# Eleven places for expert weights, a smaller descriptor scratch, and places at multiples of 256 bytes

## The edit

The kernel is built with a descriptor scratch of 4,096 bytes per partition, so that all tiles begin 12,288 bytes lower. An `Arena` steps by 256 bytes; those that keep 64 are followed by a rounding up to 256 where TensorE's operands come next. The constants lose 192 columns (the rotary tables are loaded later, by a transfer of their own), two small tiles shrink to their use, `H2T` holds two token tiles and no longer four, and the product of gate and up is written over the SiLU's result (`hids` is gone). An eleventh place, `ringy3`, is added, and the order of the places and the waits of their first loads change.

```diff
-    def __init__(self, start, end):
-        self.at, self.end = (start + 63) // 64 * 64, end
+    def __init__(self, start, end, step=256):
+        self.at, self.end, self.step = (start + step - 1) // step * step, end, step
...
-    PM = Arena(low, high)
+    PM = Arena((low + 255) // 256 * 256, high, 64)
...
-    H2 = over("H2", [128, NT, D], F32, work0 + 57344)
-    H2T = over("H2T", [128, 8, S], F32, work0 + 32768)
-    WX = Arena(work0 + 49152, work0 + 57344)
+    H2T = over("H2T", [128, 2, 8, 128], F32, work0 + 35328)
+    WX = Arena(work0 + 43520, work0 + 51712)
+    H2 = over("H2", [128, NT, D], F32, work0 + 51712)
...
-    slots = [slots[i] for i in (0, 2, 3, 1)] + ring
-    slots += [over(f"ringy{i}", [128, 4096], F32, work0 + 37248 + i * 16384) for i in range(3)]
-    slot_names = ["ringx0", "ringx2", "ringx3", "ringx1", "ring0", "ring1", "ring2", "ringy0", "ringy1", "ringy2"]
+    ry = [over(f"ringy{i}", [128, 4096], F32, work0 + 35328 + i * 16384) for i in range(4)]
+    slots = [ry[3], rx[0], rx[2], rx[3], rx[1], ring[0], ry[2], ring[1], ring[2], ry[0], ry[1]]
+    NS = len(slots)
...
             sp_chunk(i)
+            if i == 31:
+                sp.wait_ge(*at("spill", 256))
+                sp_moe(0)
...
-        for m in range(10):
-            if m == 0:
+        for m in range(1, NS):
+            if m == 1:
                 sp.wait_ge(*at("proj", 96))
-            if m == 3:
+            if m == 4:
                 sp.wait_ge(*at("proj", 112))
-            if 4 <= m < 7:
-                sp.wait_ge(*mix_used(33 + m - 4))
-            if m == 7:
+            if m == 6:
+                sp.wait_ge(*at("mt", 8))
+            if m in (7, 8):
+                sp.wait_ge(*mix_used(34 + m - 7))
+            if m == 9:
                 sp.wait_ge(*at("lg", 4))
                 sp.wait_ge(*at("h2", 4))
-            if m == 8:
+            if m == 10:
                 sp.wait_ge(*at("h2d", 128))
-            if m == 9:
-                sp.wait_ge(*at("gx0", 16))
             sp_moe(m)
...
-        for m in range(10, len(moe)):
-            sp.wait_ge(*moe_used(m - 10))
+        for m in range(NS, len(moe)):
+            sp.wait_ge(*moe_used(m - NS))
...
-            hid = hids[e % 2][:, :].rearrange("p (n j) -> p n j", j=2)
+            hid = sgs[e % 2][:, :].rearrange("p (n j) -> p n j", j=2)
...
                 if e >= 2:
-                    a.wait_ge(*at("e_hd", e - 1))
+                    a.wait_ge(*at("e_hT", e - 1))
                 a.activation(sgs[e % 2][:, :], banks[2 + e % 2][:, 0:256], ACT.Silu).then_inc(s["e_sg"], 1)
...
-                if e >= 2:
-                    v.wait_ge(*at("e_hT", e - 1))
-                v.tensor_tensor(hids[e % 2][:, :], banks[4 + e % 2][:, 0:256], sgs[e % 2][:, :], MUL).then_inc(s["e_hd"], 1)
+                v.tensor_tensor(sgs[e % 2][:, :], banks[4 + e % 2][:, 0:256], sgs[e % 2][:, :], MUL).then_inc(s["e_hd"], 1)
...
+        g.dma_start(ropes[:, :, :, :].rearrange("p a b c -> p (a b c)"), t["consts"][:, ncc:ncc + 128]).then_inc(s["mla"], 16)
...
-    nc = bacc.Bacc("TRN2", target_bir_lowering=False, num_devices=1)
+    nc = bacc.Bacc("TRN2", target_bir_lowering=False, num_devices=1, dynamic_dma_scratch_size=4096)
```

More of the change, by code:

```diff
@@ L48 @@
     ("ident", 128), ("mhalf", 8), ("invf", 1), ("tri", 128), ("gt", 128), ("lt", 128), ("ones", 128),
-    ("causal", 512), ("iota64", 64), ("iota128", 128), ("iota8m", 8), ("aid", 8), ("ovid", 16), ("jcol", 1), ("caps", 8), ("iota64x2", 128),
-    ("rcos", 64), ("rsin", 64),
+    ("causal", 512), ("iota128", 128), ("iota8m", 8), ("aid", 8), ("ovid", 16), ("jcol", 1), ("caps", 8), ("iota64x2", 128),
 ]
@@ L63, in constants @@
     at, n = const_cols()
-    c = np.zeros((128, n), np.float32)
+    c = np.zeros((128, n + 128), np.float32)
     p = np.arange(128)
@@ L77, in constants @@
     put("causal", np.where(dist >= 0, 0.0, -BIG))
-    put("iota64", np.arange(64))
     put("iota128", p)
@@ L92, in constants @@
     ang = np.arange(512, dtype=np.float32)[:, None] * inv2[None, :]
-    put("rcos", np.cos(ang).astype(np.float32).reshape(4, 128, 16).transpose(1, 0, 2).reshape(128, 64))
-    put("rsin", np.sin(ang).astype(np.float32).reshape(4, 128, 16).transpose(1, 0, 2).reshape(128, 64))
+    c[:, n:n + 64] = (np.cos(ang).astype(np.float32).reshape(4, 128, 16).transpose(1, 0, 2).reshape(128, 64))
+    c[:, n + 64:n + 128] = (np.sin(ang).astype(np.float32).reshape(4, 128, 16).transpose(1, 0, 2).reshape(128, 64))
     inv1 = (1.0 / (np.float32(10000.0) ** (np.arange(0, 64, 2, dtype=np.float32) / np.float32(64)))).astype(np.float32)
@@ L123 @@
 class Arena:
-    def __init__(self, start, end):
-        self.at, self.end = (start + 63) // 64 * 64, end
+    def __init__(self, start, end, step=256):
+        self.at, self.end, self.step = (start + step - 1) // step * step, end, step
     def take(self, shape):
         at = self.at
-        self.at = at + (int(np.prod(shape[1:])) * 4 + 63) // 64 * 64
+        self.at = at + (int(np.prod(shape[1:])) * 4 + self.step - 1) // self.step * self.step
         assert self.at <= self.end, (shape, self.at, self.end)
@@ L213 @@
     ("cy1", "xa1", 16), ("cy2", "xa2", 16), ("cy3", "xa3", 16), ("q4", "vT", 8), ("q5", "vv", 8), ("r4", "hT", 8),
-    ("r5", "attA", 8), ("cm", "hth", 8),
[1 row of a table added]
 )
@@ L271, in build @@
     early = cat["tri"][0]
-    region_a = PM.at
+    PM.at = region_a = (PM.at + 255) // 256 * 256
     hTl = sb("hTl", [128, 8, S], F32R)
@@ L283, in build @@
     vcol = sb("vcol", [128, nrow + 128])
-    sc = sb("sc", [128, 512])
-    st = sb("st", [128, 256])
+    sc = sb("sc", [128, sum(n for _, n in SCALARS)])
+    st = sb("st", [128, 112])
     ovn = sb("ovn", [128, 16], I32)
-    work0 = PM.at
-    WK = Arena(work0, high)
+    work0 = (PM.at + 255) // 256 * 256
+    WK = Arena(work0, high, 64)
     cosT = sb("cosT", [128, S], F32, WK)
@@ L324, in build @@
     sms = sbs("bst", 6, [128, 16], WK)
+    WK.at = (WK.at + 255) // 256 * 256
     ats = sbs("bat", 3, [128, NT, 128], WK)
     WT = Arena(WK.at, high)
-    WS = Arena(work0, WK.at)
+    WS = Arena(work0, WK.at, 64)
     bcs = sbs("bc", 3, [128, 4, 128], WS)
@@ L331, in build @@
     dt_, da, sp1, sp2, sp3 = sbs("dt", 5, [128, NT, 32], WT)
-    aexp = sb("aexp", [128, 32], F32, WT)
     ecum, etail, etot = sbs("ec", 3, [128, NT, 32], WT)
     cums, cumr = sbs("cum", 2, [128, 128], WT)
+    aexp = sb("aexp", [128, 32], F32, WT)
     us = sbs("u", 2, [128, 520], WT)
@@ L372, in build @@
     rows_ = sb("rows", [128, EB], I32, WR)
-    wts = sb("wts", [128, NT, 2], F32, WR)
-    work1 = WR.at
+    wts = over("wts", [128, NT, 2], F32, work0 + 16384 + 320)
+    work1 = work0 + 16896
     L = sb("L", [128, NT, 72], F32, WR)
@@ L388, in build @@
     ybuf = nc.dram_tensor("ybuf", (2 * S, D), F32, kind="Internal").ap()
-    slots = [sb(f"ringx{i}", [128, 4096], F32, RA) for i in range(4)]
-    slots = [slots[i] for i in (0, 2, 3, 1)] + ring
-    slots += [over(f"ringy{i}", [128, 4096], F32, work0 + 37248 + i * 16384) for i in range(3)]
-    slot_names = ["ringx0", "ringx2", "ringx3", "ringx1", "ring0", "ring1", "ring2", "ringy0", "ringy1", "ringy2"]
-    WE = Arena(work1, work0 + 37248)
-    WF = Arena(high - 10240, high)
+    rx = [sb(f"ringx{i}", [128, 4096], F32, RA) for i in range(4)]
+    ry = [over(f"ringy{i}", [128, 4096], F32, work0 + 35328 + i * 16384) for i in range(4)]
+    slots = [ry[3], rx[0], rx[2], rx[3], rx[1], ring[0], ry[2], ring[1], ring[2], ry[0], ry[1]]
+    slot_names = ["ringy3", "ringx0", "ringx2", "ringx3", "ringx1", "ring0", "ringy2", "ring1", "ring2", "ringy0", "ringy1"]
+    NS = len(slots)
+    WE = Arena(work1, work0 + 35328)
+    WF = Arena(high - 10752, high)
     fnrow = sb("fnrow", [128, D], F32, WF)
@@ L399, in build @@
     mrow = sb("mrow", [128, 2, 96], F32, WF)
+    ropes = sb("ropes", [128, 2, NT, 16], F32, WF)
     h2r = h2d.rearrange("t (j c) -> (t j) c", j=2)
@@ L404, in build @@
     sgs = sbs("sg", 2, [128, 256], WE)
-    hids = sbs("hid", 2, [128, 256], WE)
     hidTs = sbs("hidT", 2, [128, 2, 128], WE)
@@ L411, in build @@
     A1 = over("A1", [128, NT, D], F32, region_a)
-    RB = Arena(region_a + 16384, region_a + 65536)
+    RB = Arena(region_a + 16384, region_a + 65536, 64)
     g1_at = RB.take([128, 4096])
@@ L491, in build @@
                                                                   p=128)[:, kk * 4:kk * 4 + 4, :])]))
-    count = {name: 0 for name in slot_names}
+    count = {name: base.get(name, 0) for name in slot_names}
     mix_in, moe_in, late_in = [], [], []
@@ L499, in build @@
     for m in range(len(moe)):
-        count[slot_names[m % 10]] += 16
-        moe_in.append((s[slot_names[m % 10]], count[slot_names[m % 10]]))
+        count[slot_names[m % NS]] += 16
+        moe_in.append((s[slot_names[m % NS]], count[slot_names[m % NS]]))
     for c in range(len(late)):
-        count[slot_names[4 + c % 3]] += 16 * len(late[c][1])
```

(35 more changed lines are left out.)

## The program it belongs to

```python
def hierarchical_moe(h, w_gr, b_gr, w_er, b_er, w_gate, w_up, w_down):
    ...
    g_logits = jnp.matmul(t, w_gr).astype(jnp.float32) + b_gr.astype(jnp.float32)
    g_prob = jax.nn.softmax(g_logits, axis=-1)
    g_sel = jnp.argmax(g_logits, axis=-1)
    ...
    top_v, top_i = lax.top_k(e_sel_logits, MOE_TOP_K)          # 2 of the 8 experts of the group
    weights = g_gate[:, None] * jax.nn.softmax(top_v, axis=-1)
    ...
    def expert_block(args):
        xblk, e = args
        hid = jax.nn.silu(xblk @ w_gate[e]) * (xblk @ w_up[e])
        return hid @ w_down[e]
    ...
    out = jnp.zeros((n_tok, d), jnp.float32).at[buf_tok].add(yb.astype(jnp.float32) * buf_w[:, None])
```

## Baseline

| | |
|---|---|
| median of 3 runs | 2465.08 us (2465.02 to 2465.22) |
| the profiled execution's own time | 2463.1 us |
| its span | 2461.8 us |
| TensorE matmul (PE), busy | 2247.3 us, 91% |
| VectorE (DVE), busy | 936.1 us, 38% |
| ScalarE (ACT), busy | 700.9 us, 28% |
| GpSimd (POOL), busy | 587.6 us, 24% |
| expert weight loads, issue to landing | 45 to 46 us each |
| queue of the sync engine's transfers | 533.72 MB, 54.9% of 16 engines' span |
| queue of GpSimd's transfers | 28.98 MB, 3.5% |
| chain that ended last | PE 59%, DMA 28%, DVE 6%, ACT 3% |

### One profiled run, no edit

How to read it: one execution, slowest core, us unless ns; L and a number is a source line. 1 busy time by engine, 2 the same in 40 slices (tenths; PEclk the granted TensorE clock), 3 DMA queues, 4 the chain that set the end, 5 groups by cost and what they waited for, 6 DMA issues and landing times.

```text
span 2461.8 us, 32513 instructions
## 1 busy us (share of the span) xinstructions
PE 2247.3 (91%) x13122; PEld 1658.3 (67%) x13122; DVE 936.1 (38%) x1817; ACT 700.9 (28%) x1379; POOL 587.6 (24%) x685
## 2 busy tenths in 40 slices
PE   7999999999999989988788888888779998999999
PEld 5776888888888565554444444444447766888887
DVE  5677677776422241110000000000027575542441
ACT  4545556565221010000000000000014475331330
POOL 4443576675100111111111111111114160000000
PEclk9999999999999999999999999999999999999999
DMA  7332243343436489999999999999984212122220
GB/s 188 97 80 71 89 133 108 111 147 129 167 124 249 161 348 426 427 426 427 426 425 426 427 427 426 426 426 427 428 335 141 87 35 69 69 103 103 103 100 37
DMA packets 149593, 575.46 MB, mean 234 GB/s; under 512 B 14972, under 2 KB 75928, under 8 KB 124736
## 3 DMA queue, kind: packets, MB, share of 16 engines
q1 hardware_dynamic: 127440, 533.72, 54.9%
q0 software_dynamic: 16288, 28.98, 3.5%
q10 hardware_dynamic: 5712, 10.62, 1.5%
HBM read 562.69 MB, written 31.52 MB: 241 GB/s over the span
## 4 chain that ended last, share of the span: by engine, by line
PE 59%; DMA 28%; DVE 6%; ACT 3%; issue 2%; POOL 2%; ACTq 0%; DVEq 0%; POOLq 0%
PE ps L689 14%; PE ps L691 13%; PE ps L690 13%; DMA ringx<-in_w_expert_up 8%; DMA ringx<-in_w_expert_gate 7%; PE ps L1051 6%; DMA ringy<-in_w_expert_gate 4%; PE ps L1081 3%; DMA ringy<-in_w_expert_up 3%; PE ps L953 2%; PE ps L682 2%; DMA ringx<-in_w_expert_down 2%; DMA ring<-in_w_expert_gate 2%; DMA ring<-in_w_expert_up 1%; PE ps L794 1%
## 5 line engine op out<-in xcount | busy, mean ns | idle before, releaser
L2316 DVE TENSOR_TENSOR hid<-ps,sg 128x256 f32<-128x256 f32 x64 | 27.2, 425 | 823.8 <-issue 808.5
L689 PE MATMUL ps<-hTh,hb 128*128 128x512 f32 x576 | 237.6, 412 | 3.0 <-DVE ringr L1887 3.0
L1051 PE MATMUL ps<-ringx,gxT 128*64 128x256 f32 x1664 | 200.3, 392 | 40.9 <-DMA ringx<-in_w_expert_up 26.1
L691 PE MATMUL ps<-hTh,ringr 128*128 128x512 f32 x576 | 226.4, 393 | 0.0
L690 PE MATMUL ps<-hTl,hb 128*128 128x512 f32 x576 | 225.7, 392 | 0.0
L1674 ACT COPY ys<-ps 128x512 f32<-128x512 f32 x64 | 37.5, 585 | 622.4 <-PE ps L1081 622.4
L1051 PEld LDWEIGHTS ps<-ringx,gxT 128*64 128x64 f32 x1664 | 135.1, 135 | 113.9 <-issue 67.4
L2738 POOL DMA_INDIRECT gx<-h2d,rows x64 | 65.5, 1024 | 506.3 <-PE ps L682 437.9
L1887 DVE TENSOR_TENSOR ringr<-ring,hb 128x1024 fp32r<-128x1024 f32 x112 | 147.7, 1320 | 89.8 <-ACT hb L1400 89.0
L1051 PE MATMUL ps<-ring,gxT 128*64 128x256 f32 x1216 | 145.5, 390 | 28.4 <-DMA ring<-in_w_expert_up 17.8
L1051 PE MATMUL ps<-ringy,gxT 128*64 128x256 f32 x1216 | 145.3, 390 | 28.0 <-DMA ringy<-in_w_expert_up 17.5
(11 more groups left out here) (458 smaller groups left out, 4641.6 us busy)
## 6 DMA issues: line engine op xcount, KB each, us to landing
ringx<-in_w_expert_gate SPq DMA_DIRECT2D x26, 2048.0 KB, 45.4
ringx<-in_w_expert_up SPq DMA_DIRECT2D x26, 2048.0 KB, 46.1
ringx<-in_w_expert_down SPq DMA_DIRECT2D x25, 2048.0 KB, 46.0
ring<-in_w_expert_down SPq DMA_DIRECT2D x19, 2048.0 KB, 46.2
ring<-in_w_expert_gate SPq DMA_DIRECT2D x19, 2048.0 KB, 45.6
ring<-in_w_expert_up SPq DMA_DIRECT2D x19, 2048.0 KB, 46.0
ringy<-in_w_expert_down SPq DMA_DIRECT2D x19, 2048.0 KB, 46.1
ringy<-in_w_expert_gate SPq DMA_DIRECT2D x19, 2048.0 KB, 45.5
```

Of the source, the lines that this page charges most:

```text
L689: pe.matmul(o, lh, rh, start=start and n == 0, stop=False)
L691: m = pe.matmul(o, ll, rh, start=False, stop=stop and n == len(ks_) - 1)
L1051: m = pe.matmul(b[c * 64:c * 64 + 64, 0:256].rearrange("p (n j) -> p n j", j=2), gxTs[e % 2][:, k % 4, k // 4 * 64:k // 4 * 64 + 64], w4[: ...
```

## Timing with the edit

The kernel needs nearly the same time, 0.48% less.

The changed kernel takes 2452.82 us (median of 5 runs, 2451.88 to 2453.14) against 2465.02 us before; the ratio is 0.9952, with a 95% interval of 0.9940 to 0.9965. That is 12.2 us less, where 5.2 us were forecast, and outside the stated range.

The account below looks back on a forecast made before the run. The prediction took full DMA engines to bound the kernel from 900 us to 1817 us. It summed 2465.1 - 4.7 = 2460.4 us, less half a microsecond for addresses: 2459.9 us, with 2454.0 to 2463.5 us as the range.

Parts of the forecast that it names:

- the bound: From 900 us to 1817 us the DMA engines are full at 426 GB/s, while TensorE waits for expert weights.
- the worth of the place: Expert loads: one more 2,048 KB load, 4.9 us, goes into the idle gap; the last loads land 4.7 us earlier.
- the restart: At 898.7 us, when loads resume after the first place's use: costs some 0.2 us of the 4.9 us.
- the step on the addresses: Even addresses of places and tiles: priced at little, 0.5 us, with matmuls on ring and ringy at 390 ns each.
- TensorE's own share: Second half's first projections, 398 against 389 ns: 2 to 4 us if the address is the reason; 0.5 us counted.
- The danger that did not come: Spilled quarters or gathers around 890 us land late, an estimated 5 us each, ending at about 2470 us; chance of slower 0.10.

## Looking back

### Why the prediction was wrong

**The main cause of the measured outcome.** Loading the experts' weights sets the time of 918 us of the kernel before, with the DMA engines full. Two changes act there, each for about 5 us. One is the eleventh place: with the place taken out of the changed kernel the stretch grew from 908.7 to 913.2 us, and the ratio to the kernel before from 0.9952 to 0.9972 (intervals 0.9940 to 0.9965 and 0.9961 to 0.9984). The other is that all places now start at a multiple of 256 bytes: seven of the ten had started 128 bytes past one, and their packets of 16 KB took 616 to 617 ns where those to the three others took about 612 ns. With the places of the kernel before aligned, and the descriptor scratch made smaller, which by itself changed nothing, the stretch fell from 918.5 to 913.6 us and the kernel from 2463.97 to 2459.45 us, ratio 0.9981 (0.9971 to 0.9990). The two add up: 4.9 + 4.5 us of the 9.8 us (918.5 - 908.7) between the stretches of the kernel before and the changed one.

**Right: the bound, and the worth of the place.** The prediction said that the DMA engines are full from 900 us to the end of the experts, that one load of 4.9 us moves into an idle gap, that 0.2 us of it are lost at the restart, and that all behind shifts: 4.7 us. Taking the place away measured 4.5 us in the trace and 4.9 us in the ratios. The 0.2 us of the restart was not measured by itself.

**Wrong: the step on the addresses.** The prediction priced the even addresses "at little", 0.5 us. It asked only what an address does to TensorE, compared the matmuls on places of either kind (390 ns each), and took 426 GB/s as given. But a place is read by TensorE and written by DMA, and in that stretch the second sets the time; the destination's address was never priced. The same trace held the answer: it ran both kinds of place side by side, 616 against 612 ns a packet. 4.4 ns on each of an engine's eight packets is 35 ns a load, and the seven places of ten take 135 of 192 loads: 4.8 us. This term, measured as 4.9 us where 0.5 us stood for all that addresses do, makes most of the miss of 7.0 us.

**The mechanism.** With every tile of the changed kernel moved up by 128 bytes, packets took 617.5 ns on average against 612.1 ns, 0.9% more, loads began every 5.051 us and not 5.002 us, and the kernel took 2460.87 us. The Trainium skill, DMA: Bandwidth & Descriptors, section "How a descriptor splits into AXI transactions", says that a descriptor not starting at a multiple of 256 bytes has its first transaction begin at the boundary below, and that the unused bytes cost beats of 32 B. By that, 128 bytes are 4 beats on the 512 of a packet, an estimate of 0.8%; the mean of the packets agrees in size, with 0.9%. The section words it for what a transaction reads, and here the address that moved is the one that is written. The single packets do not look like it: four beats more would lengthen each of them alike, by an estimated 5 ns (4 of 512 on 611 ns), but with all places 128 bytes off 43% still took 611 or 612 ns, as 99% do with all aligned, and 37% took more than 615 ns, up to some 646 ns. So why the address costs time stays open. That the address is the reason was shown, both ways: moving every tile off the multiple brought the long packets to all places, and moving the places of the kernel before onto it took them away, though the other tiles of the expert part went off it there.

**Undersized: TensorE's own share.** The prediction named 2 to 4 us if the address were the reason for the slow first projections, and put in 0.5 us. The second block got about 1.4 us shorter, mean of three kernels against three, and 1.2 us of it are found in its products of split factors (one group of their matmuls went from 394 to 390 ns). The kernel moved by 128 bytes as a whole shows the same 396 and 390 ns as the aligned one, so the absolute address is not it; it goes with whether the tiles that one product reads lie alike modulo 256. Within the kernel before, the same three matmuls took 680 ns on the low parts of a factor that lie like the other tiles of the product and 693 to 694 ns on those that lie 128 bytes off. Which of the tiles have to agree stays open. The comparison that the prediction made, 390 ns on expert places of either kind, could not show this, since those matmuls read factors that are not split.

**The danger that did not come.** The strongest way to the other side was GpSimd waiting for descriptor space. With the scratch of 4,096 bytes as the only change the kernel took 2463.55 us, ratio 1.0002 (0.9992 to 1.0011), and the stretch stayed at 918.5 us.

What remains: 4.9 us, 4.5 us and 1.4 us are 10.8 us, the medians differ by 12.2 us and the two spans by 10.0 us; the interval of the ratio runs from 8.6 to 14.8 us, so nothing more can be told apart here.

### What to carry to other kernels

Where full DMA engines set the time, look at the start address of every tile that they write, modulo 256, before taking the rate as given: 128 bytes past the multiple cost 0.9% of a 16 KB packet here on average, and a kernel with both kinds of tile shows it in its own packet times. A buffer more in a stream that is full is worth one load if it can be filled while the engines stand idle, and no more. An address that does nothing to the reader of a tile can still slow its writer; ask both. On TensorE, look whether the tiles of one split product lie alike modulo 256.

### What the runs showed of the hardware

- A packet of 16 KB from HBM into a place at a multiple of 256 bytes took 612 ns, into one 128 bytes further 616 to 618 ns. Over the full stretch the rate was 429 GB/s with all places at 0, 426 with seven of ten at 128, and 425 with all at 128. With all at 0, 99% of the packets took 611 or 612 ns; with all at 128 they were spread from 611 to some 646 ns, 43% of them at 611 or 612 ns.
- With 28.98 MB in GpSimd's direct and indirect transfers, a descriptor scratch of 4,096 bytes made no difference to the kernel's time: 2463.55 against 2463.97 us with one that is 12,288 bytes larger.
- Three 128x512 matmuls of TensorE that make one product of split factors took 680 ns where all tiles that they read lay alike modulo 256, at 0 or at 128, and 693 to 694 ns where the low part of one factor lay 128 bytes off.
